# Reordering steps inside the chunked RWKV-7 scan of a two-layer transformer

**Trace summary.** One profiled execution on the slowest core, in us unless ns is written; L12 is line 12 of the kernel. 1 busy time (PEld: TensorE's weight loads), 2 busy tenths in 40 slices (PEclk: granted clock), 3 DMA queues, 4 the chain that ended last, 5 costly groups with the idle time before them and its releaser, 6 DMA issues. The chain is left out here.

```text
span 1806.1 us, 37311 instructions
## 1 busy us (share of the span) xinstructions
PE 1769.2 (98%) x15389; PEld 1542.9 (85%) x15389; DVE 1252.4 (69%) x1913; ACT 946.2 (52%) x1670; POOL 324.0 (18%) x359
## 2 busy tenths in 40 slices
PE   8999999999999999999999999999999999999998
PEld 6777888869999888878886698999999988999997
DVE  5346777667777676567568578677777887777776
ACT  7633444445644444345379566544445865444454
POOL 4012577623200000000034104000006040000000
PEclk9999999999999999999999999999999999999999
DMA  5222000102233333172300222333334113333331
GB/s 198 94 70 70 27 4 4 36 7 89 94 109 102 106 104 115 55 162 75 92 1 1 70 71 71 105 106 105 106 117 134 55 36 106 105 106 106 105 100 65
DMA packets 152252, 148.27 MB, mean 82 GB/s; under 512 B 13692, under 2 KB 150042, under 8 KB 152090
## 3 DMA queue, kind: packets, MB, share of 16 engines
q1 hardware_dynamic: 151964, 145.91, 26.2%
q10 hardware_dynamic: 126, 0.04, 0.0%
HBM read 143.84 MB, written 2.10 MB: 81 GB/s over the span
## 5 line engine op out<-in xcount | busy, mean ns | idle before, releaser
L1855 DVE TENSOR_TENSOR weight_low<-weight_ring,weight_high 128x1024 fp32r<-128x1024 f32 (+2 forms) x250 | 254.0, 1024 | 147.6 <-ACT weight_high L1843 147.5
L1843 ACT CAST weight_high<-weight_ring 128x1024 fp32r<-128x1024 f32 (+2 forms) x250 | 215.3, 865 | 246.9 <-PE psum L248 116.0
L1890 PE MATMUL psum<-tail_x_high,weight_high 128*128 128x256 f32 x1008 | 282.8, 281 | 0.9 <-DVE weight_low L1855 0.6
L1891 PE MATMUL psum<-tail_x_low,weight_high 128*128 128x256 f32 x1008 | 282.4, 280 | 0.0
L1892 PE MATMUL psum<-tail_x_high,weight_low 128*128 128x256 f32 x1008 | 282.4, 280 | 0.0
L1890 PEld LDWEIGHTS psum<-tail_x_high,weight_high 128*128 128x128 f32 x1008 | 189.7, 188 | 3.3 <-DVE weight_low L1855 0.9
L1891 PEld LDWEIGHTS psum<-tail_x_low,weight_high 128*128 128x128 f32 x1008 | 189.7, 188 | 1.6
L1892 PEld LDWEIGHTS psum<-tail_x_high,weight_low 128*128 128x128 f32 x1008 | 189.7, 188 | 0.0
L246 PE MATMUL psum<-tail_hidden_high,weight_high 128*128 128x512 f32 (+1 forms) x400 | 147.8, 370 | 0.2 <-DVE tail_hidden_low L4052 0.2
L248 PE MATMUL psum<-tail_hidden_high,weight_low 128*128 128x512 f32 (+1 forms) x400 | 147.5, 369 | 0.0
L247 PE MATMUL psum<-tail_hidden_low,weight_high 128*128 128x512 f32 (+1 forms) x400 | 147.4, 368 | 0.0
(11 more groups left out here) (559 smaller groups left out, 4754.9 us busy)
## 6 DMA issues: line engine op xcount, KB each, us to landing
weight_ring<-in_w_ff SPq DMA_DIRECT2D x32, 1024.0 KB, 5.3
weight_ring<-in_ffn_w_gate SPq DMA_DIRECT2D x22, 1024.0 KB, 5.3
weight_ring<-in_ffn_w_up SPq DMA_DIRECT2D x22, 1024.0 KB, 5.5
weight_ring<-in_ffn_w_down SPq DMA_DIRECT2D x32, 512.0 KB, 4.5
weight_ring<-in_rw_in SPq DMA_DIRECT2D x10, 1024.0 KB, 5.3
weight_ring<-in_attn_w_in SPq DMA_DIRECT2D x9, 1024.0 KB, 5.3
weight_ring<-in_ffn_w_down SPq DMA_DIRECT2D x8, 768.0 KB, 4.7
weight_ring<-in_w_out SPq DMA_DIRECT2D x4, 1024.0 KB, 5.0
```

Of the source, the lines that this page charges most:

```text
L1843: last = act.copy(high, source)
L1855: last = dve.tensor_tensor(low, source, high, ALU.subtract)
L1890: pe.matmul(out, w_hi, x_hi, start=kk == 0 and not more, stop=False, skip_group_check=more)
L1891: pe.matmul(out, w_hi, x_lo, start=False, stop=False, skip_group_check=more)
```

**Timings so far.**

- time, median of 3 runs: 1808.58 us (1807.88 to 1810.41)
- profiled execution: 1807.88 us, span 1806.1 us
- TensorE (PE) busy: 1769.2 us, 98%
- VectorE (DVE) busy: 1252.4 us, 69%
- ScalarE (ACT) busy: 946.2 us, 52%
- GpSimd (POOL) busy: 324.0 us, 18%
- granted TensorE clock: 1.00 over the span
- window 243.00 to 270.80 us, one pair: PE 26.17, DVE 21.25, ACT 13.85, POOL 20.84 us busy
- the same pair, VectorE: `q` add ends 244.83, `cum` scan starts 250.00 and takes 1.24, first inverse add (L1158) starts 251.16
- TensorE pauses put down to "issue" near four pair ends: 1.08, 0.95, 0.91, 1.27 us

**Computes.**

```python
def delta_rule_scan(r, w, k, v, a, b):
    ...
    def step(S, inp):
        r_t, w_t, k_t, v_t, a_t, b_t = inp
        sa = jnp.einsum('bhvk,bhk->bhv', S, a_t)
        S = (S * w_t[:, :, None, :] + sa[..., None] * b_t[:, :, None, :]
             + v_t[..., None] * k_t[:, :, None, :])
        return S, jnp.einsum('bhvk,bhk->bhv', S, r_t)
    ...

def rwkv7_time_mix(h, w_in, mu, w0, w2, a0, a2, g2, k_k, k_a, r_k, lnx_g, lnx_b):
    ...
    kk = heads(k * k_k).astype(jnp.float32)
    kk = kk / jnp.maximum(jnp.sqrt(jnp.sum(jnp.square(kk), axis=-1, keepdims=True)), 1e-12)
    k = k * (1.0 + (a - 1.0) * k_a)
    ...
    y = delta_rule_scan(r_h, heads(decay), k_h, v_h, -kk, kk * a_h)
    ...
    bonus = (jnp.sum(r_h * k_h * r_k, axis=-1, keepdims=True) * v_h).reshape(B, T, MIX_WIDTH)
    return (y + bonus) * g, q_mem
```

**Patch.** Nothing is computed differently; steps change places in the engines' lists:

- TensorE: `turn0` and `turn1` go from behind the `ab` products to ahead of them; `bonus_sum` of the next pair goes from behind the `wu` products to ahead of them.
- ScalarE: the copy `tok0` goes ahead of the copies `ab0` and `ab1`; `root` (Ln, Exp) of the next pair goes from behind the copy of `x` for head 1, level 4 to ahead of it.
- VectorE: the `rk` multiply, formerly behind the last level, goes directly behind `kk` (end of level 4); `read_key` is merged into `unit_key`.

```diff
--- before.py
+++ after.py
@@ -328,12 +328,12 @@
 
 def main_steps():
     both = range(2)
-    pe = ["b", "ab", "turn0", "turn1", "k", "x0_1", "x1_1", "turn2", "turn3", "m0_1", "t0_1", "m1_1"]
+    pe = ["b", "turn0", "turn1", "ab", "k", "x0_1", "x1_1", "turn2", "turn3", "m0_1", "t0_1", "m1_1"]
     for lv in range(2, 6):
         pe += [f"x0_{lv}", f"t1_{lv - 1}", f"x1_{lv}", f"m0_{lv}"] + ([f"t0_{lv}"] if lv < 5 else []) + [f"m1_{lv}"]
         pe += ["av"] if lv == 2 else []
     pe += ["wu0", "wu1", "out"]
-    act = ["ab0", "ab1", "tok0", "tok1", "x0_1", "x1_1", "tok2", "tok3", "x0_2", "x1_2", "a_side", "x0_3", "av", "x1_3", "x0_4", "x1_4",
+    act = ["tok0", "ab0", "ab1", "tok1", "x0_1", "x1_1", "tok2", "tok3", "x0_2", "x1_2", "a_side", "x0_3", "av", "x1_3", "x0_4", "x1_4",
            "x0_5", "x1_5", "wu0", "wu1", "h", "y"]
     dve = [f"{n}{e}" for n in ("inv_T", "inv_T_eye", "rb", "inv", "aks") for e in both] + ["m0_1", "t0_1", "m1_1"]
     for lv in range(2, 6):
@@ -756,7 +756,6 @@
                 scan.clip(dve, 0)
             if s == 21:
                 scan.unit_key(dve, 0)
-                scan.read_key(dve, 0)
             if s == 22:
                 scan.against(dve, 0)
             if s == 24:
@@ -904,7 +903,7 @@
         pe.wait_ge(placed, heads)
 
 
-Scan = namedtuple("Scan", "square still root decays clip decay_sum new_key unit_key read_key against bonus middles scaled_keys reader key_norm bonus_sum begin_act begin_dve begin_pool begin_pe main act_s dve_p pe_s state temps")
+Scan = namedtuple("Scan", "square still root decays clip decay_sum new_key unit_key against bonus middles scaled_keys reader key_norm bonus_sum begin_act begin_dve begin_pool begin_pe main act_s dve_p pe_s state temps")
 
 
 def scan_chunks(k, t, passes, mix):
@@ -1019,8 +1018,6 @@
         pool_p.wait(dve, "b", p, 1)
         dve_p.wait(dve, "ah", p, 1)
         dve_p.did("kk", dve.scalar_tensor_tensor(kk, blk(slab, SLAB_K + p), col(cols["rw_k_k"], p), rn, ALU.mult, ALU.mult))
-
-    def read_key(dve, p):
         pe_p.wait(dve, "kk_sum", p)
         dve_p.wait(dve, "k_new", p)
         dve_p.did("rk", dve.scalar_tensor_tensor(rk_sum[:], blk(slab, SLAB_R + p), col(cols["rw_r_k"], p), kn, ALU.mult, ALU.mult))
@@ -1107,11 +1104,11 @@
 
                 if prep_next:
                     square(act, p + 1)
+                keep_tok(0)
                 for e in range(2):
                     pe_s.wait(act, "ab", p)
                     pool_s.wait(act, f"below5_{e}", p, 1)
                     act_s.did(f"ab{e}", act.copy(ab[e][:], low(bank_x[e])))
-                keep_tok(0)
                 keep_tok(1)
                 keep_x(0, 1)
                 keep_x(1, 1)
@@ -1130,9 +1127,9 @@
                 act_s.did("av", act.copy(a_av[:, :, :, HD:P], ps[:, 6, :].rearrange("p (e q v) -> p e q v", e=2, q=TT)))
                 keep_x(1, 3)
                 keep_x(0, 4)
-                keep_x(1, 4)
                 if prep_next:
                     root(act, p + 1)
+                keep_x(1, 4)
                 keep_x(0, 5)
                 keep_x(1, 5)
                 if prep_next:
@@ -1196,7 +1193,6 @@
                     if not prep_next and lv == 3:
                         k.split_low(dve, 0, 0, len(FRONT) + 1)
                 if prep_next:
-                    read_key(dve, p + 1)
                     against(dve, p + 1)
                     bonus(dve, p + 1)
                 pe_s.wait(dve, "out", p)
@@ -1304,17 +1300,17 @@
                 pe_s.did("b", last)
                 if p == 0:
                     t.banks_free(pe, 1)
+                act_p.wait(pe, "v_still", p)
+                dve_p.wait(pe, "bonus", p)
+                act_s.wait(pe, "av", p, 1)
+                turn(0)
+                turn(1)
                 act_s.wait(pe, "y", p, 1)
                 dve_s.wait(pe, "q", p, 1)
                 for q in range(TT):
                     for e, rows, c, cs in quads:
                         last = mm(ps[cs, bank_x[e], q * CH:(q + 1) * CH], ah[rows, chunk(q, c)], bh[rows, chunk(q, c)])
                 pe_s.did("ab", last)
-                act_p.wait(pe, "v_still", p)
-                dve_p.wait(pe, "bonus", p)
-                act_s.wait(pe, "av", p, 1)
-                turn(0)
-                turn(1)
                 if p == 0:
                     t.banks_free(pe, 0)
                 for q in range(TT):
@@ -1350,6 +1346,8 @@
                         pe_s.did("av", last)
                         if prep_next:
                             key_norm(pe, p + 1)
+                if prep_next:
+                    bonus_sum(pe, p + 1)
                 for e in range(2):
                     act_s.wait(pe, "av", p)
                     dve_s.wait(pe, f"m{e}_5", p)
@@ -1357,8 +1355,6 @@
                         for cs in halves:
                             last = mm(ps[cs, bank_t[e], q * P:(q + 1) * P], inv_T[e][cs, q, :], a_av[cs, e, q, :])
                     pe_s.did(f"wu{e}", last)
-                if prep_next:
-                    bonus_sum(pe, p + 1)
                 act_s.wait(pe, "wu0", p)
                 act_s.wait(pe, "wu1", p)
                 w, u = slice(0, HD), slice(HD, P)
@@ -1386,7 +1382,7 @@
         def _(sp):
             close.load(sp)
 
-    return Scan(square, still, root, decays, clip, decay_sum, new_key, unit_key, read_key, against, bonus, middles, scaled_keys, reader, key_norm, bonus_sum,
+    return Scan(square, still, root, decays, clip, decay_sum, new_key, unit_key, against, bonus, middles, scaled_keys, reader, key_norm, bonus_sum,
                 begin_act, begin_dve, begin_pool, begin_pe, main, act_s, dve_p, pe_s, state, temps)
 
 
```

**After the run.** The edit cost 0.65% of the run time.

The changed kernel took 1820.53 us (1819.8 to 1821.7, 4 runs) against 1808.3 us (1807.88 to 1810.41, 4 runs) before: 12.2 us more, ratio 1.0065, 95% interval 1.005 to 1.0082. The profiled execution has a span of 1819.3 us against 1806.1 us, at a granted clock of 1.00 in both.

A forecast was written before the change was run, and what follows sets the result against it. It took TensorE's waits to count, busy 26.2 of about 27.8 us a pair. Three waits made 1.85 us a pair, 9.3 us for five; less 2 us, net 7.3 us longer: 1815.9 us, between 1811.0 and 1819.5 us.

The forecast's parts named there:

- Ln and Exp ahead of the copy of x: Head 1, level 4: the copy starts near 262.30 instead of 261.2, delaying the m product about 0.8 us a pair.
- The rk multiply ahead of the last add: VectorE's 0.74 us multiply precedes the add the last m product needs; little slack there, about 0.35 us more a pair.
- The bonus sum ahead of the wu products: TensorE's 1.05 us sum no longer covers the copy of w_u for head 1; TensorE waits about 0.7 us a pair.
- Two transposes ahead of the ab products: At a pair's opening they fill TensorE's 0.74 us wait for the q add; given little, as VectorE's 6.3 us run stays.
- Two microseconds taken off because TensorE's pauses would fall together with the new waits: Unnamed TensorE pauses of about 1 us in each pair may partly coincide with new waits: 2 us off in all.

The follow-up runs named there:

- all of the change but its early part: Ln and Exp, rk multiply and bonus sum moved, turn0, turn1 and tok0 left in place, against the kernel before: 1817.57 us against 1808.7 us.
- the early part alone: Only turn0 and turn1 moved ahead of the ab products and tok0 ahead of the ab copies, against the kernel before: 1811.12 us against 1808.26 us.

**Why the prediction was wrong in size.**

The direction was right: the kernel got slower. The forecast was 7.3 us more than before, 1815.9 us, with a range up to 1819.5; it took 12.2 us more, 1820.53 us.

The main cause of the longer time is that the change puts work for the next pair ahead of products and copies that TensorE needs at once: Ln and Exp ahead of a copy of x, the rk multiply ahead of an inverse add, the bonus sum ahead of the wu products. TensorE, which was nearly without a wait in the second half of a pair, now waits three times there in each of five pairs. From ScalarE's copy of av to the first out product (called the middle stretch below) a pair took 10.34 us before and 12.42 us after, 10.38 us more in five pairs. With all of the change but its early part, the kernel took 1817.57 us against 1808.7 us; with the early part alone, 1811.12 us against 1808.26 us.

1. **Ln and Exp ahead of the copy of x: 0.8 us a pair, right.** The prediction read that Ln cannot start before VectorE's clip and that the copy then starts 1.1 us late. Moved alone, they lengthen the middle stretch by 0.77 us in each pair (10.34 to 11.11 us), and the kernel took 1811.11 us against 1808.26.

2. **The rk multiply ahead of the last add: 0.35 us a pair, nearly right.** Moved alone it makes 0.47 us a pair; the kernel took 1811.17 us against 1808.26. The multiply takes 0.74 us, and the rest of it fell into slack in front of the add.

3. **The bonus sum ahead of the wu products: 0.7 us a pair, too small.** The step said that the sum (1.05 us) had covered the copy of w_u and would now cover nothing. That held. The size took the copy of 0.59 us and 0.1 us for the two hand-overs. Added to the moved multiply, the moved sum lengthens the middle stretch by 0.96 us a pair. Before, TensorE's wu products took 1.90 us (265.13 to 267.03 us) before they gave way to the sum; after the change 2.74 us pass from their start at 242.82 to the out products at 245.56, so the uncovered stretch is 0.84 us: 0.59 us of copy and 0.25 us on its two sides. Where the other 0.12 us of the 0.96 went is open. The Trainium skill, "Perfetto Trace Analysis", section "Tensor Engine Instruction (MATMUL, LD_WEIGHTS)", says that the end drawn for a matmul is an estimate, and that the acknowledgement from PSUM and the spreading of the semaphore still come behind it. The trace agrees in that TensorE's idle time alone (0.78 us) is less than what the starts of the instructions give (0.84 us).

   These three were summed to 1.85 us a pair and measured 2.08 us together: 10.4 us instead of 9.3 us in five pairs. The three measured apart come to 2.2 us, so they share 0.1 us.

4. **Two transposes ahead of the ab products: no cost, wrong.** The prediction held that VectorE's nearly unbroken run of 6.3 us behind the q add (VectorE's last step of a pair) sets the start of the levels, that nothing in the change shortens it, and so gave the early part neither gain nor cost. The run was read rightly: before, the first inverse add follows it without a gap in the four pairs looked at. What was left out is that the early part can lengthen it, and that a second chain runs beside it: ab products, ab copies on ScalarE, GpSimd's first mask (0.7 to 1.0 us), first x products, two more transposes, first m product. The two moved transposes take 1.03 us. In three of the five openings behind a q add they fill a wait of 0.71 to 0.74 us, and the ab copies move back by 0.23 to 0.25 us; the copy of av follows by 0.23 to 0.25 us in the two of them whose pair prepares another. In the other two a pause of about 1 us inside the b products had already used up that wait, so there was nothing to fill, and the ab copies move back by 1.23 us (1.27 to 2.50) and 0.79 us (1.66 to 2.45) behind q. There the second chain had about 0.4 us of room: the m product started 1.22 us ahead of the add before, and starts 0.81 us ahead of it now that the add waits for it. So the add now waits for the m product (0.73 us of idle VectorE), and the copy of av comes 0.88 and 0.44 us later. Over five pairs the openings are 1.8 us longer. With the transposes alone moved, and ScalarE's copies in their old order, the kernel took 1811.03 us against 1808.7; of the 2.7 us by which the scan grew in that trace, 1.3 us lie in two middle stretches, where VectorE and GpSimd met as told in the last section.

5. **Two microseconds taken off because TensorE's pauses would fall together with the new waits: wrong.** The pauses that the profile puts down to issue, which no named instruction ends, sum to 5.74 us over the scan before and to 6.0 us after at the same places, the ends of the pairs (6.4 us with two short ones in the last pair). They stand among the out and b products, where up to eight products start within 0.12 us, behind the new waits and not beside them. With all of the change but its early part they were 5.57 us. With the single parts moved they were 4.35 us (Ln and Exp alone) to 6.2 us (the rk multiply alone), so they do vary by over a microsecond between kernels, but not with the size of the new waits. The traces say more about them: in all eight, the five pauses of over 0.5 us (40 in all) end 1.2 to 1.5 us behind the end of a 16 KB transfer on the DMA queue that the page of the profile calls instruction (q8), while these transfers end 3.2 to 7.8 us apart. It looks as if TensorE waits there for its own instructions, which it uses up fastest among those short products; no run tried it.

The miss between the forecast (7.3 us) and the scan in the profile (12.6 us) is thus 2.0 us of allowance, 1.8 us for the opening, 1.1 us for the sizes of the three waits, 0.3 us in the stretch behind the out products and 0.1 us in the last pair. The first two are the steps that failed. Another 0.6 us of the profile's 13.2 us lies ahead of the scan and is not the change's.

**What to carry to other kernels.**

Small work for the next round is free only where the engine would wait anyway, and it is worth most where it covers a hand-over (product, copy, product): moving 1.05 us of TensorE work out of such a gap cost 0.96 us although the work itself was unchanged. Before filling a wait with work longer than the wait, follow what the delayed instruction feeds on every engine, and look at several rounds: in two of five rounds the wait to be filled was not there. And an allowance for pauses needs a row that shows that they move.

**What was not expected of the hardware.**

Two engines slow each other, and which of them loses depends on the order in which they start. With the transposes alone moved, VectorE's rk multiply started 0.02 us behind GpSimd's product of bh, both with two operands in SBUF, and took 1.79 us instead of 0.74; TensorE then waited 0.60 us for it:

```profile
238.40 1.27 POOL L1061 TENSOR_TENSOR front_bh<-front_bh,mixer_mixed 128x512 f32<-128x512 f32 x1 [0.25 <-ACT mixer_mixed L995]
238.42 1.79 DVE L1026 SCALAR_TENSOR_TENSOR mixer_mixed<-rwkv_slab,columns_a,mixer_mixed 128x512 f32<-128x512 f32 x1
...
240.36 1.10 PE L1077 MATMUL psum<-mixer_mixed,head_ones 128*128 128x512 f32 x2 [0.60 <-DVE mixer_mixed L1026]
```

In the same pair of the kernel before, the multiply started first, and GpSimd's product took 1.73 us (1.73 to 1.81 us in all five pairs):

```profile
237.84 0.74 DVE L1026 SCALAR_TENSOR_TENSOR mixer_mixed<-rwkv_slab,columns_a,mixer_mixed 128x512 f32<-128x512 f32 x1
```
```profile
237.98 1.73 POOL L1061 TENSOR_TENSOR front_bh<-front_bh,mixer_mixed 128x512 f32<-128x512 f32 x1 [0.24 <-ACT mixer_mixed L995]
```

The Trainium skill, "SBUF — State Buffer", section "Who interferes with whom", states that a VectorE instruction with two SBUF inputs contends with a GpSimd instruction that reads SBUF, that the port pair they share is an exclusive lock, and that the order of issue decides which of them is blocked. The trace agrees: the multiply ends at 240.21 us, 0.54 us behind the end of GpSimd's product at 239.67, so it seems to do most of its work only then. This happened in two pairs with the transposes alone moved, and in one with the early part alone, and the middle stretches of these pairs are 0.64, 0.64 and 0.72 us longer than before, a part of the 2.3 and 2.9 us of the two kernels; in the whole change the multiply has already ended by then (240.67 us, GpSimd's product starts at 241.90 and takes 1.27), and no such wait appears.
